# Two residual steps and the start of a gated-linear-attention mixer put in another order, with the second residual's additions on GpSimd

### What does this kernel compute?

```python
# first block
h_lat = modulate(rms_norm(lat, norm_g[i, 0]), mod_l[:, 0], mod_l[:, 1])
h_ctx = modulate(rms_norm(cx, norm_g[i, 0]), mod_c[0], mod_c[1])
y_lat, y_ctx = gla_mixer(h_lat, h_ctx, ...)        # context states first, then a scan by chunks
lat = lat + mod_l[:, 2] * rms_norm(y_lat, norm_g[i, 1])                     # first residual
h = modulate(rms_norm(lat, norm_g[i, 2]), mod_l[:, 3], mod_l[:, 4])
lat = lat + mod_l[:, 5] * rms_norm(swiglu(h, ffn_w_in, ffn_w_out), norm_g[i, 3])   # second residual
# second block
x = x + 0.5 * swiglu_2(rmsnorm(x, ffn1_norm), w1, w3, w2)
...
```

### Which lines change?

The second residual's chunks 1 to 7 are added to x by GpSimd (`add_y`), with GpSimd's root of the new x between chunks 2 and 3. In both residuals VectorE's two half splits of the second weight unit, the mean square of x and the scaled chunks of y change places; chunk 7's product of x and y moves behind chunk 0's addition, and the sums that need it move into `first_pair` behind its first group. In the mixer, the last context values are copied ahead of a weight split, the first `turn_keys` goes ahead of the last `context_state` with two waits of its own, and `mod_map(7)` goes ahead of the scores. Some `keep_busy` counts change.

```diff
@@ -530,7 +530,16 @@
                 pool.wait_ge(y_scaled, m + 1)
                 nc.gpsimd.tensor_tensor(xT[:, m], xT[:, m], y_gla[:, m], ALU.add).then_inc(x_added, 1)
             inverse_root(PAIRS)
+
+            def add_y(chunks):
+
+                for m in chunks:
+                    pool.wait_ge(y_scaled, KD + m + 1)
+                    nc.gpsimd.tensor_tensor(xT[:, m], xT[:, m], y_ffn[:, m], ALU.add).then_inc(x_added, 1)
+
+            add_y((1, 2))
             inverse_root(PAIRS, 2 * PAIRS)
+            add_y(range(3, KD))
 
             cnt.expect(chunk_done, KD // 2)
             cnt.expect(sum_step, 2 * (KD - 1))
@@ -878,9 +887,6 @@
                 values_of_pair(3)
                 context_unit(h + 1)
             mod_map(5)
-            context_state(HG - 1)
-            filled[3] = filled[4] = False
-
             def turn_keys(h):
 
                 if h:
@@ -950,13 +956,18 @@
                     m.then_inc(o_turned, 1)
 
             for h in range(HG):
+                if h == 0:
+                    pe.wait_ge(ctx_tok, cnt.upto(ctx_tok, HG))
+                    pe.wait_ge(log_gate, cnt.upto(log_gate, 16))
                 turn_keys(h)
+                if h == 0:
+                    context_state(HG - 1)
+                    filled[3] = filled[4] = False
                 r_half(h, 0)
                 if h == 0:
                     mod_map(6)
+                    mod_map(7)
                 scores(h)
-                if h == 0:
-                    mod_map(7)
                 if h == 0:
                     pe.wait_ge(free[7], cnt.next(free[7]))
                     filled[7] = False
@@ -1008,7 +1019,6 @@
 
             def gla_sums():
 
-                keep_busy(4, 2)
                 pe.wait_ge(sum_step, cnt.next(sum_step, KD - 1))
                 wide_sums(4, dec_k[2], True, False)
                 keep_busy(0, 2)
@@ -1024,16 +1034,21 @@
 
                 pe.wait_ge(y_terms, 14 + 11)
                 wide_sums(0, dec_k[0], True, False)
-                keep_busy(3, 5)
+                keep_busy(3, 1)
                 pe.wait_ge(pair_out[1], cnt.now(pair_out[1]))
                 wide_sums(0, tmp[0], False, True).then_inc(sums_ready, 1)
                 pe.wait_ge(y_terms, 14 + 12)
                 wide_sums(6, dec_k[1], True, False)
-                pe.wait_ge(y_mixed, cnt.next(y_mixed, 2 * (KD - 1)))
-                wide_sums(6, tmp[1], False, True)
+                keep_busy(3, 2)
                 spread_roots(5, 0)
                 pe.wait_ge(sum_step, cnt.next(sum_step, KD - 1))
                 wide_sums(4, dec_k[2], True, False)
+                keep_busy(3, 5)
+
+            def ffn_last_sums():
+
+                pe.wait_ge(y_mixed, cnt.next(y_mixed, 2 * (KD - 1)))
+                wide_sums(6, tmp[1], False, True)
                 pe.wait_ge(y_squared, 3 * KD)
                 wide_sums(4, tmp[2], False, True).then_inc(sums_ready, 1)
 
@@ -1053,6 +1068,8 @@
                         m = mm(bank[2 * u + c][:], weights(u, k, c)[0], a_lo[:, k], False, k == KD - 1)
                         if k == KD - 1:
                             m.then_inc((silu_in, up_ready)[u], 1)
+                    if roots_at is not None and (u, k) == (0, 0):
+                        ffn_last_sums()
                     if (u, k) == roots_at:
                         spread_roots(4, 2 * PAIRS, roots_spread)
                 filled[0] = filled[1] = filled[2] = filled[3] = False
@@ -1060,7 +1077,7 @@
             gla_sums()
             keep_busy(3, 3)
             spread_roots(4, PAIRS)
-            keep_busy(0, 8)
+            keep_busy(0, 7)
 
             def ffn(f, up_after=None):
 
@@ -2215,8 +2232,8 @@
             middle_parts(0)
             less_middle(1)
             mod_parts(11, 14)
+            context_values(3)
             split_lo(0)
-            context_values(3)
             split_lo(1)
             context_state_out(3)
 
@@ -2350,17 +2367,14 @@
                 if half:
                     m.then_inc(lo_done[s], 1)
 
-            def residual_roots(n):
+            def y_root(n):
 
                 dve.wait_ge(sums_ready, cnt.next(sums_ready))
                 V.tensor_scalar(col4[:, 0:PAIRS], wide((6, 0)[n]), 1.0 / D, EPS, ALU.mult, ALU.add).then_inc(var_done, 1)
-                lo_half(1, 0)
-                if n:
-                    lo_half(1, 1)
+
+            def x_mean_square(n):
+
                 dve.wait_ge(root_done, cnt.next(root_done))
-                if n:
-                    dve.wait_ge(roots_ready, cnt.next(roots_ready))
-                    y_by_root(1, 0)
                 dve.wait_ge(sums_ready, cnt.next(sums_ready))
                 q, r = ssq[:, 0:PAIRS], root4[:, 0:PAIRS]
                 before = x_var[:] if n == 0 else col4[:, PAIRS:2 * PAIRS]
@@ -2372,14 +2386,12 @@
                 V.tensor_tensor(q, q, r, ALU.mult).then_inc(dve_step, 1)
                 dve.wait_ge(dve_step, cnt.next(dve_step))
                 V.scalar_tensor_tensor(col4[:, c0:c0 + PAIRS], q, 1.0 / D, before, ALU.mult, ALU.add).then_inc(var_done, 1)
-                if n == 0:
-                    dve.wait_ge(roots_ready, cnt.next(roots_ready))
 
             def y_by_root(n, m):
 
                 y = (y_gla, y_ffn)[n]
                 V.tensor_tensor(y[:, m], y[:, m], bank[(7, 5)[n]][:], ALU.mult).then_inc(y_scaled, 1)
-                if n or m == 0:
+                if m == 0:
                     dve.wait_ge(y_scaled, KD * n + m + 1)
                     V.tensor_tensor(xT[:, m], xT[:, m], y[:, m], ALU.add).then_inc(x_added, 1)
 
@@ -2390,9 +2402,11 @@
                     y_terms_of(0, m, (y_squared, 2 * m + 1), 2 * m + 2)
                 if n < 3:
                     split_lo(n % 2)
-            residual_roots(0)
-            for m in range(3):
-                y_by_root(0, m)
+            y_root(0)
+            x_mean_square(0)
+            dve.wait_ge(roots_ready, cnt.next(roots_ready))
+            y_by_root(0, 0)
+            lo_half(1, 0)
             dve.wait_ge(root_done, cnt.next(root_done))
             dve.wait_ge(roots_ready, cnt.next(roots_ready))
 
@@ -2413,9 +2427,11 @@
                 cnt.expect(scaled)
 
             norm_mod(0)
+            y_by_root(0, 1)
+            lo_half(1, 1)
+            lower_mod(0)
             norm_mod(1)
-            lower_mod(0)
-            lo_half(1, 1)
+            y_by_root(0, 2)
             lower_mod(1)
             y_by_root(0, 3)
             for m in range(2, KD):
@@ -2731,7 +2747,7 @@
                         split_lo(0)
                     if f == 0:
                         y_terms_at(CPU * p)
-                        if p != 2:
+                        if p < 2:
                             y_terms_at(CPU * p + 1)
                     elif f == 1 and p < 3:
                         x_lower(CPU * p, next_gains)
@@ -2739,13 +2755,21 @@
 
             ffn(0)
 
-            residual_roots(1)
+            y_root(1)
+            lo_half(1, 0)
+            dve.wait_ge(roots_ready, cnt.next(roots_ready))
+            y_by_root(1, 0)
+            cnt.expect(pair_out[1])
+            y_terms_of(1, KD - 1, None, None)
             x_lower(0, lambda m: col("ffn1_g", m))
+            lo_half(1, 1)
             y_by_root(1, 1)
             for m in range(2, KD + 1):
                 if m < KD:
                     y_by_root(1, m)
                 x_lower(m - 1, lambda m: col("ffn1_g", m))
+                if m == 2:
+                    x_mean_square(1)
             dve.wait_ge(root_done, cnt.next(root_done))
             ffn(1, lambda m: col("ffn1_g", m), lambda m: col("mix_g", m))
             for m in (6, 7):
```

### What does the profiler show before the change?

One profiled execution on the slowest core, in us unless ns is written; L12 is line 12 of the kernel. 1 busy time (PEld: TensorE's weight loads), 2 busy tenths in 40 slices (PEclk: granted clock), 3 DMA queues, 4 the chain that ended last, 5 costly groups with the idle time before them and its releaser, 6 DMA issues.

```text
span 1571.6 us, 23036 instructions
## 1 busy us (share of the span) xinstructions
PE 1554.9 (99%) x9758; PEld 1401.0 (89%) x9758; DVE 1099.0 (70%) x1264; ACT 669.4 (43%) x848; POOL 118.8 (8%) x106
## 2 busy tenths in 40 slices
PE   9999999999999999999999999999999999999998
PEld 7888888889999899889899889888988898998997
DVE  5898755688668567699667648646447886785675
ACT  4554275445445425445435425321223452452541
POOL 0100000020000000000000000354006000000000
PEclk9999999999999999999999999999999999999999
DMA  9544510222322322313323322333212222232231
GB/s 386 197 172 161 214 54 28 83 75 85 108 81 108 134 81 108 108 56 106 104 85 108 120 94 79 138 121 107 81 54 81 81 94 94 108 113 103 108 108 54
DMA packets 35878, 172.05 MB, mean 109 GB/s; under 512 B 3008, under 2 KB 5312, under 8 KB 26176
## 3 DMA queue, kind: packets, MB, share of 16 engines
q1 hardware_dynamic: 31424, 153.80, 27.4%
q0 software_dynamic: 4352, 16.78, 3.1%
HBM read 168.47 MB, written 2.10 MB: 109 GB/s over the span
## 4 chain that ended last, share of the span: by engine, by line
PE 82%; DVE 10%; DMA 3%; issue 2%; ACT 2%; POOL 0%; DVEq 0%; POOLq 0%; ACTq 0%; SPq 0%
PE bank L588 81%; DMA raw_pair<-in_ffn_in 3%; DVE form_slot L2548 3%; DVE sum_form L2542 1%; DVE raw_pair L2542 1%; DVE both L2495 1%; ACT form_slot L1738 1%; DVE x_form L2522 0%; DVE qd L2013 0%; DVE xT L2384 0%; ACT w_all L1407 0%; DVE hs L2506 0%; DVE y_ffn L2381 0%; DVE a_lo L2432 0%; DVE w_all L1935 0%
## 5 line engine op out<-in xcount | busy, mean ns | idle before, releaser
L588 PE MATMUL bank<-x_form,form_slot 128*128 128x256 f32 x4536 | 547.7, 283 | 3.4 <-ACT snap_a L1745 1.9
L588 PEld LDWEIGHTS bank<-x_form,form_slot 128*128 128x128 f32 x4536 | 545.9, 192 | 5.6 <-ACT snap_a L1745 2.5
L588 PE MATMUL bank<-g_slot,unit_slot 128*128 128x512 f32 (+1 forms) x1614 | 361.4, 385 | 0.0
L588 PEld LDWEIGHTS bank<-g_slot,unit_slot 128*128 128x128 f32 x1614 | 298.6, 188 | 60.1
L1738 ACT ACTIVATE form_slot<-raw_pair 128x1024 fp32r<-128x1024 f32 x135 | 140.4, 1054 | 235.2 <-PE bank L588 123.9
L588 PE MATMUL bank<-a_hi,w_all 128*128 128x512 f32 x768 | 233.8, 393 | 1.6 <-ACT a_hi L1848 0.9
L2548 DVE TENSOR_TENSOR form_slot<-raw_pair,form_slot 128x1024 fp32r<-128x1024 f32 x135 | 164.1, 1221 | 73.3 <-ACT form_slot L1738 73.2
L588 PEld LDWEIGHTS bank<-a_hi,w_all 128*128 128x128 f32 x768 | 143.1, 188 | 34.0 <-issue 3.8
L588 PE MATMUL bank<-a_lo,w_all 128*128 128x512 f32 x384 | 141.9, 390 | 0.2 <-DVE a_lo L2403 0.2
L1935 DVE TENSOR_TENSOR w_all<-w_raw,w_all 128x2048 fp32r<-128x2048 f32 x38 | 89.8, 2363 | 50.7 <-ACT w_all L1407 50.6
L1407 ACT ACTIVATE w_all<-w_raw 128x2048 fp32r<-128x2048 f32 x40 | 76.5, 1913 | 114.0 <-PE bank L588 114.0
(11 more groups left out here) (313 smaller groups left out, 1823.3 us busy)
## 6 DMA issues: line engine op xcount, KB each, us to landing
raw_pair<-in_ffn_in SPq DMA_DIRECT2D x54, 1024.0 KB, 5.1
w_raw<-in_ffn_out SPq DMA_DIRECT2D x24, 1024.0 KB, 5.0
mod_raw<-in_mod POOLq DMA_DIRECT2D x16, 1024.0 KB, 5.5
w_raw<-in_ffn_in SPq DMA_DIRECT2D x12, 1024.0 KB, 4.8
w_raw<-in_gla_in SPq DMA_DIRECT2D x10, 1024.0 KB, 5.4
w_raw<-in_mix_in SPq DMA_DIRECT2D x10, 1024.0 KB, 4.7
w_raw<-in_ffn_out SPq DMA_DIRECT2D x12, 768.0 KB, 4.2
mod_w<-in_mod SPq DMA_DIRECT2D x8, 1024.0 KB, 18.5
```

The costliest lines, as they stand in the source:

```text
L588: return pe.matmul(out, lhs, rhs, start=first, stop=last, skip_group_check=True)
```

### What were the times without the change?

| what | value |
|---|---|
| time, median of 3 | 1572.92 us (1571.53 to 1576.04) |
| the profiled execution | 1573.41 us, span 1571.6 us |
| TensorE busy | 1554.9 us, 99% of the span |
| VectorE busy | 1099.0 us, 70% |
| ScalarE busy | 669.4 us, 43% |
| GpSimd busy | 118.8 us, 8% |
| chain that ended last | TensorE 82%, VectorE 10%, DMA 3% |

### Faster or slower?

The edit hardly moved the run time (+0.37%).

The changed kernel takes 1578.58 us (median of 8 executions, 1577.35 to 1580.04) where the kernel before takes 1572.27 us (1570.53 to 1576.04): a ratio of 1.0037 with a 95% interval of 1.0028 to 1.0046. By this ratio, which the text goes by, the change costs 5.8 us; the two medians are 6.3 us apart. The profiled execution of the changed kernel took 1577.35 us with a span of 1575.5 us, the shortest of its eight; the one of before took 1573.41 us. The two traces differ by 3.9 us of span, so the remaining 2 us must be read from the medians and not from these two traces.

The account below looks back on a forecast made before the run. TensorE, busy for 99% of the span, was taken to bound the kernel. The terms 1.1 + 0.3 + 0.2 = 1.6 us took 1572.92 to about 1571.3 us, with a range of 1567.5 to 1575.0 us.

Parts of the forecast that it names:

- The second residual: Second residual: seven additions of 0.69 us leave VectorE; 0.2 us won, mostly from VectorE being free sooner for the next network.
- The slower way that was named: Second residual: GpSimd delivers later chunks so late that TensorE waits some 0.9 us at each of five; about 1575.8 us.
- The first residual: First residual: mean square about 0.6 us forward, second half split earlier; 0.3 us won, at most 1.
- The start of the scan: Start of the scan: copying the context values before a weight split closes TensorE's gap of 1.23 us; 1.1 us won.
- the short wait for the last modulation map: Start of the scan: a short TensorE wait that may come in place of the closed gap; no size given.

### Why was the prediction wrong?

The change was forecast to win 1.6 us of 1572.9 and lost 5.8 us. The main cause is the second residual: with that part alone, the kernel took 1576.28 us where the kernel before took 1572.60 us beside it, 3.7 us. There VectorE hands each scaled chunk of y to GpSimd, which adds it to x, ScalarE takes the upper part, and VectorE then needs that upper part for the lower one. VectorE works in order and had scaled only one chunk ahead, so it stood 1.3 to 1.9 us at every second chunk, 6.2 us in all, for 4.8 us of additions that had left it. It ended the residual 3.6 us later than before (0.9 us of it brought along from the first residual), and TensorE stood 2.46 us (before, 0.26 us) for a weight split that VectorE does behind that residual. From the last chunk of the first network's output to the product behind that wait the time was 31.38 us before and 34.02 to 34.05 us in all four profiled kernels with GpSimd's additions one chunk ahead.

- The second residual was to win 0.2 us, mostly from VectorE being free sooner for the next network. This is the step that failed: the part lost 3.7 us. Seven additions of 0.69 us did leave VectorE, but busy time that leaves an engine isn't time won when the engine then waits for the work to come back. With the additions on VectorE again in the changed order, the changed kernel's 34.04 us fell to 32.04; with GpSimd adding but VectorE scaling three chunks ahead they fell to 31.97, TensorE's wait to 0.40 us and the kernel to 1575.46 us (ratio to the kernel before 1.0017, interval 1.0008 to 1.0027, against 1.0037, 1.0028 to 1.0046). So 2 of the 2.7 us are neither GpSimd's rate nor the new order, but the return trip with too little ahead of it; 0.6 to 0.7 us stay in both kernels and go with the new order, which both have.
- The slower way that was named had TensorE wait at each of five late chunks, as GpSimd's 1.25 us for an addition stand in the way. It was seen in kind, but put at the wrong place. TensorE ended the first pair of units 1.4 us later than before, 0.9 us of which it brought along from the first residual, so the chunks themselves cost it half a microsecond. The lateness was on VectorE, and it reached TensorE as one wait of 2.46 us that began 6.4 us after the last chunk's lower part. That the price put on this way, about 2.9 us, lies near what the part lost is luck, as the path was another.
- The first residual was to win 0.3 us, from an earlier mean square and an earlier half split of the second weight unit. It lost 0.9 us: 172.7 us in place of 171.8 for its stretch, and 171.7 with that part in the old order. The second half split was moved to where GpSimd's first addition runs, and that addition took 2.19 us in place of 1.3, so that VectorE stood 0.51 us for it. The prediction left out that the two would run side by side. That the collision makes the whole 0.9 us is read from the trace, not shown by a run of its own.
- The start of the scan was to win 1.1 us by closing a gap of 1.23 us. The gap closed, and the short wait for the last modulation map that was named as possible, and put at nothing in the sum, turned out as 1.98 us, as TensorE came to the last modulation map before VectorE had summed it; behind it sixteen products of the scores took 3.17 us, mostly at half clock, 2.03 us before. With the mixer's part alone the kernel took 1573.42 us beside 1572.60 (ratio 1.0006, 0.9997 to 1.0015): nothing won. All five profiled kernels with the new start had this wait and half clock behind it, and came to the scan's outputs at 200.4 to 202.4 us. Of the three with the old start, the kernel before fell to half clock behind its gap (200.4 us), and the one that kept full clock from its start on came there at 198.6 us.

By parts the loss adds up to 3.7 us (second residual, 2.4 to 5.2 by its interval) plus 0.9 us (first residual, from traces) plus 0.8 us (mixer, within its uncertainty), 5.4 of 5.8 us. What stays open is the spread between executions: with the additions on VectorE the profiled execution, at a span of 1571.2 us, was the shortest of ten, and their median of 1576.39 us is more than the trace explains. Some of the spread is TensorE's clock, described below. An estimate from the clock recorded with each execution: its mean was 0.9968 over the changed kernel's eight and 0.9981 over thirty of the kernel before, and 0.0013 of 1572 us is 2 us, about what the two profiled executions, both at 0.998, leave of the 5.8 us. The new start of the scan goes with it: the mean was 0.99704 over the 49 executions of the five kernels that have it and 0.99796 over 71 with the old one, 1.4 us by the same estimate. No run set the clock alone, so this share isn't shown.

### What carries over to other kernels?

Before work is moved to an idle engine, follow the data back: if the engine that gave it away needs the result soon and works in order, its waits take the place of the work, and issuing the giving instructions several chunks ahead takes most of those waits away. Here that made good 2 of 2.7 us and won nothing over leaving the work where it was. Look beyond the stage for the price, since an engine that comes late out of a stage is paid for at the next thing that only it can do. An instruction that swaps places should be checked for what now runs beside it, and a closed gap for the next semaphore in line.

### What did the runs show of the hardware?

GpSimd's addition of 128x512 float32 values takes 1.27 to 1.30 us in the kernel before, VectorE's 0.69 us. The two engines hold each other up with some operands only. Beside VectorE's half split, which reads two tensors of SBUF, the addition that was ready 0.16 us after its start took 2.19 us and ended 1.13 us after the split; beside GpSimd's block of additions in the kernel where VectorE scales three chunks ahead, VectorE's lower part, which also reads two SBUF tensors, took 1.45 us in place of 0.75 and GpSimd's five additions 1.54 us each, while the scaling of y, with one of its inputs in PSUM, stayed at 0.68 us. The Trainium skill, page "SBUF — State Buffer", section "Who interferes with whom", says that a VectorE instruction with two SBUF inputs contends with a GpSimd instruction that reads SBUF and that one with at most one SBUF input, outside the modes that use two ports, doesn't; these rows agree.

TensorE fell to half clock (1.2 of 2.4 GHz) behind the new wait at the start of the scan in all five profiled kernels that have it, and not for the same time in each. Before the wait it had done products of one column for 0.95 us, and behind it did such products again for 1.05 us. Busy time by stretch, the changed kernel, then the one where VectorE scales three chunks ahead (columns: stretch, its length, then busy time and instructions of TensorE, its weight loads, VectorE, ScalarE and GpSimd, the granted clock, DMA share and GB/s):

```profile
186.00:188.00 2.00, 0.31 (x3) 0.31 (x3) 1.56 (x3) 0.24 (x1) 0.00 (x0) 1.00 0.02 8
188.00:190.00 2.00, 2.00 (x16) 2.00 (x16) 1.08 (x6) 0.00 (x0) 0.00 (x0) 0.82 0.75 197
190.00:192.00 2.00, 2.00 (x11) 1.91 (x10) 0.38 (x2) 0.00 (x0) 0.00 (x0) 0.50 0.97 418
192.00:194.00 2.00, 2.00 (x9) 1.75 (x8) 1.97 (x4) 0.00 (x0) 0.00 (x0) 0.83 0.97 418
```

```profile
188.00:190.00 2.00, 1.77 (x9) 1.77 (x9) 0.18 (x1) 0.00 (x0) 0.00 (x0) 0.51 0.54 123
190.00:192.00 2.00, 2.00 (x10) 2.00 (x11) 1.27 (x6) 0.00 (x0) 0.00 (x0) 0.50 0.91 369
192.00:194.00 2.00, 2.00 (x11) 1.91 (x10) 0.24 (x1) 0.00 (x0) 0.00 (x0) 0.50 0.94 401
194.00:196.00 2.00, 2.00 (x9) 1.69 (x8) 1.97 (x4) 0.00 (x0) 0.00 (x0) 0.78 0.37 156
```

Both had the same wait of 1.98 us, and the second came to the scan's outputs 2.0 us later (202.4 against 200.4 us), 0.5 us of which it had brought along to the wait. The kernel before paid in the same way: behind its gap of 1.23 us eight products of the context state took 3.41 us, which took 1.89 us in the changed kernel at full clock, yet with the old order put back a gap of 1.22 us was followed by full clock. Behind the wait of the second residual the same holds: of the four profiled kernels that have it, three went on at full clock after 2.46 or 2.47 us, and one, with the first residual in the old order, had a granted clock of 0.63 and 0.51 in the next two stretches of 2 us after 2.40 us. A wait of TensorE thus has its own length and a price behind it that differs from one execution to the next, which one trace alone doesn't show.
